# A hybrid decoder step on one core: two chunks of the sample's pages share one load of the queries, in four turned buffers, with a page ring of 14 places

## The chip, the cores and the metric

The kernel runs on one core of one Trainium2 chip. The metric is the device time of one execution, in microseconds (us). PE is TensorE, with its weight loads shown apart as PEld; DVE is VectorE, ACT is ScalarE, POOL is GpSimd, SP is SyncE. A small q behind an engine's name (SPq, ACTq) means its queue of instructions that issue DMAs.

## The reference

One layer of a decoder with 1024 prompt tokens and 8 sample tokens (one new token for each of 8 sequences). Both go through a mixer (attention on a compressed latent, beside a retention branch) and then through an expert layer that reads 128 rows of two tables for each token. The change touches only the sample's attention. Cut to it:

```python
kr_all  = concat([cache_krope[page_table], krope])          # 8 sequences x (4096 + 1) keys of 32
ckv_all = concat([cache_ckv[page_table], ckv])              # 8 sequences x (4096 + 1) keys of 256
s = (einsum('bqhc,bkc->bhqk', q_abs, ckv_all)
     + einsum('bqhr,bkr->bhqk', q_pe, kr_all)) * scale      # 8 heads, one query each
p = softmax(s)
o_lat = einsum('bhqk,bkc->bqhc', p, ckv_all)
```

The cache lies in pages of 128 keys, 32 pages for each of the 8 sequences, in an order that the page table gives.

## The kernel before

The program goes through nine fronts: t = 0 to 7 for the prompt's tiles of 128 tokens, and t = 8 (T) for the 8 sample tokens. Beside each front run the expert rows of the tile before it: POOL gathers one row of 1024 floats per token for each step (`pool_gathers`, L728) into a ring of 9 places. DVE takes the dot products of the u rows (L2148), every 16 of them become a set of coefficients `gcoef` (L2165), ACT turns each coefficient into a diagonal matrix `diags` (L2254), and PE adds up the v rows with two products of 512 columns (L1190), or DVE does (L2174). The function `beside` deals these expert steps out by hand-written shares: a front's generator yields, and so many pairs of steps follow. In the sample's attention 35 pairs are dealt over 65 yields, and each of those pairs is 8 PE instructions of 512 columns, two DVE dots and two ACT diagonals. I call such a pair an expert turn. Every engine has the same order of yields, and each one runs through its own program in order.

The sample's attention is a loop over the sequences b = 0 to 7 and, in each, over 8 chunks c = 0 to 7 of 4 pages (512 keys). I call one (b, c) a slot and number the chunks g = 8b + c. For a chunk:

- SP loads its 4 pages of 128 KB each (`load_pages`, L664), ACT issues the loads of the 4 small rope pages (`load_ropes`, L1623). They go to place g % PAGE_SLOTS of a ring of 16 places, which are spread over buffers that are idle by then (KV, wbuf, z, xr, uk).
- DVE turns the chunk (`turn`, L2087 and L2088): it transposes the page and its rope part in blocks of 32x32 into one of two buffers `turned`. In slot c it turns chunk c + 2, and waits for the scores of the chunk that held that buffer.
- PE makes the scores (`score`, L1107): nine products, each with its own 128x128 block of queries as weights (`qsc`, which lies in decays or state, and `qsc_rope` in knat) and 128 columns of the turned chunk. The profile shows two instructions for each fp32 product, so a chunk has 18.

One step behind, sequence b - 1 is finished during the first slots of b: PE transposes the maxima (slot 0, L1125), turns them into a column (slot 1, L1129), sums the exponentials (slot 2, L1133, L1134), multiplies the probabilities with all 32 pages (slot 3, `values`, L1141; it signals `s_pv` once per chunk, and only then is that chunk's place of the ring free), and turns the result (slot 4, L1153). In slot 6 comes the new key's score (L1116). DVE and ACT have their parts between them: `half_max`, `row_maxima` and `weights` on DVE, `exponents`, `scaled` and `turned_out` on ACT. In slot 7 ACT writes the next sequence's queries into `qsc` and `qsc_rope` (`stage_queries`, L1588, L1590), which the next slot 0 waits for.

Behind the attention come the blocks of the sample's other weights, 512 KB a load, in order on SP (`sp_blocks`, L566). From the block "rg" on they go round 10 places, the first 6 of which lie in KV on the ring's first places. `wait_w_free` says what each waits for.

## Time and profile before

| | us |
|---|---|
| median of 3 runs | 4161.53 |
| the three runs | 4161.53, 4172.78, 4159.66 |
| the profiled execution | 4134.78 |
| its span, from which the trace's times count | 4133.0 |
| the sample's attention in it, first score to last score | 3603.95 to 3912.9 |

The profiled execution is 0.64% below the median of the runs. Times of the trace are measured against its own 4134.78. The rows themselves stand in a section below.

### The profile page before, as it was taken

How to read it: one execution, taken by the hardware profiler on the slowest of the kernel's cores; microseconds unless marked ns; L12 is line 12 of the kernel's file. 1: busy time of each engine (PE TensorE's matmuls, PEld its weight loads, DVE VectorE, ACT ScalarE, POOL GpSimd, SP SyncE). 2: the span in 40 equal slices, each digit the busy share in tenths (PEclk: the TensorE clock that was granted, in tenths of full speed). 3: DMA queues.
4: the chain of work that ended last, by engine and by line, in shares of the span. 5: the costliest groups of instructions: out<-in, count | busy, mean ns of one | idle time of the engine just before them, and what ended most of it. 6: DMA issues, size and time to landing. Idle time of an engine off the chain costs nothing.

```text
span 4133.0 us, 39221 instructions
## 1 busy us (share of the span) xinstructions
PE 3237.0 (78%) x11253; PEld 1588.6 (38%) x11253; DVE 2704.7 (65%) x6214; ACT 742.9 (18%) x2277; POOL 2527.7 (61%) x2069
## 2 busy tenths in 40 slices
PE   7887877876889876877988777877888777599954
PEld 3334333432344332433444233423344333366622
DVE  2156667767777568766886577756875577556554
ACT  2112111220112111211122022211122120111121
POOL 0005766777667767776667677666767677445462
PEclk9998999988999999889999999999999997799987
DMA  5668999999999999999999999999999999999996
GB/s 181 219 219 304 398 393 397 359 395 389 397 375 389 402 402 338 368 399 398 398 367 403 402 380 358 386 401 391 386 384 399 391 371 331 326 311 365 348 356 246
DMA packets 576043, 1489.93 MB, mean 360 GB/s; under 512 B 90267, under 2 KB 147236, under 8 KB 575812
## 3 DMA queue, kind: packets, MB, share of 16 engines
q0 software_dynamic: 297216, 1082.26, 68.3%
q1 hardware_dynamic: 238514, 392.77, 26.5%
q10 hardware_dynamic: 40098, 12.39, 1.3%
q8 instruction: 92, 1.51, 0.2%
q14 instruction: 123, 1.00, 0.1%
HBM read 1477.01 MB, written 10.20 MB: 360 GB/s over the span
## 4 chain that ended last, share of the span: by engine, by line
PE 36%; DMA 25%; POOL 17%; DVE 11%; issue 8%; ACT 3%; ACTq 1%; SPq 0%; POOLq 0%; DVEq 0%
DMA rows<-in_peer_v_dram,pe_id 16%; POOL rows L728 16%; PE PS L1190 12%; PE PS L823 11%; DMA rows<-in_peer_u_dram,pe_id 3%; PE PS L1107 3%; DVE rows L2148 3%; PE PS L832 2%; DMA wbuf<-in_w_out_dram 2%; PE PS L788 1%; DMA wbuf<-in_peer_w_q_dram 1%; DVE xr L2174 1%; PE PS L968 1%; PE PS L948 1%; DMA wbuf<-in_w_in_dram 1%
## 5 line engine op out<-in xcount | busy, mean ns | idle before, releaser
L728 POOL DMA_INDIRECT rows<-in_peer_u_dram,pe_id x1024 | 1259.9, 1230 | 880.0 <-DVE pe_id L1953 297.4
L1190 PE MATMUL PS<-rows,diags 128*128 128x512 f32 x2544 | 1344.0, 660 | 484.0 <-DMA rows<-in_peer_v_dram,pe_id 443.7
L728 POOL DMA_INDIRECT rows<-in_peer_v_dram,pe_id x1024 | 1248.3, 1219 | 671.6 <-DVE dots L2148 377.8
L2148 DVE CUSTOM_DVE_ANT_0 rows<-rows,px 128x1024 f32<-128x1024 f32 x1024 | 1242.0, 1223 | 525.0 <-DMA rows<-in_peer_u_dram,pe_id 520.4
L1190 PEld LDWEIGHTS PS<-rows,diags 128*128 128x128 f32 x2544 | 485.8, 206 | 1132.4 <-issue 979.2
L823 PE MATMUL PS<-wbuf,xt 128*128 128x512 f32 (+1 forms) x1696 | 780.4, 595 | 73.5 <-DMA wbuf<-in_w_in_dram 31.3
L2174 DVE SCALAR_TENSOR_TENSOR xr<-rows,gcoef,xr 128x1024 f32<-128x1024 f32 x388 | 498.3, 1284 | 149.1 <-issue 135.4
L823 PEld LDWEIGHTS PS<-wbuf,xt 128*128 128x128 f32 x1696 | 320.1, 196 | 494.3 <-issue 347.2
L823 PE MATMUL PS<-wbuf,wide 128*128 128x512 f32 (+1 forms) x736 | 341.6, 606 | 35.2 <-ACT wide L1301 14.8
L2254 ACT ACTIVATE diags<-ident,gcoef 128x128 f32<-128x128 f32 x636 | 231.4, 399 | 218.6 <-PE PS L1190 100.6
L823 PEld LDWEIGHTS PS<-wbuf,wide 128*128 128x128 f32 x736 | 143.6, 200 | 215.9 <-issue 162.5
L788 PE MATMUL PS<-ident,WK 128*128 128x128 f32 x572 | 96.0, 311 | 91.3 <-DVE WK L1867 47.7
L832 PE MATMUL PS<-wbuf,KV 128*128 128x512 f32 (+1 forms) x352 | 156.0, 565 | 0.0
L788 PEld LDWEIGHTS PS<-ident,WK 128*128 128x128 f32 x572 | 78.4, 161 | 139.2 <-DVE WK L1867 56.1
L1290 ACT ACTIVATE z<-PS 128x512 f32<-128x512 f32 (+1 forms) x60 | 32.8, 567 | 469.9 <-PE PS L823 210.6
L968 PE MATMUL PS<-KV,WK 128*128 128x64 f32 x576 | 81.9, 290 | 29.9 <-ACT WK L1445 29.9
L1290 ACT ACTIVATE WK<-PS 128x512 f32<-128x512 f32 x42 | 25.1, 597 | 429.9 <-PE PS L823 280.0
L948 PE MATMUL PS<-KV,qt 96*128 96x512 f32 (+3 forms) x192 | 79.6, 525 | 27.3 <-DVE mx L1816 25.7
L832 PEld LDWEIGHTS PS<-wbuf,KV 128*128 128x128 f32 x352 | 65.7, 190 | 77.2 <-issue 77.2
L968 PEld LDWEIGHTS PS<-KV,WK 128*128 128x128 f32 x576 | 73.0, 200 | 45.9 <-ACT WK L1445 40.2
L1440 ACT ACTIVATE WK<-WK,nmx 128x128 f32<-128x128 f32 (+7 forms) x64 | 49.5, 774 | 206.3 <-DVE nmx L1820 206.3
L1859 DVE TENSOR_TENSOR xr<-PS,xr 128x512 f32<-128x512 f32 x16 | 11.1, 692 | 113.8 <-PE PS L823 113.8
(375 smaller groups left out, 2682.0 us busy)
## 6 DMA issues: line engine op xcount, KB each, us to landing
wbuf<-in_w_in_dram SPq DMA_DIRECT2D x274, 512.0 KB, 10.1
wbuf<-in_peer_w_q_dram SPq DMA_DIRECT2D x134, 512.0 KB, 12.1
wbuf<-in_w_ob_dram SPq DMA_DIRECT2D x66, 512.0 KB, 8.5
wbuf<-in_w_out_dram SPq DMA_DIRECT2D x66, 512.0 KB, 11.1
wbuf<-in_w_oa_dram SPq DMA_DIRECT2D x36, 512.0 KB, 8.1
rows<-in_peer_u_dram,pe_id POOLq DMA_INDIRECT x1028, 9.3
rows<-in_peer_v_dram,pe_id POOLq DMA_INDIRECT x1024, 9.3
KV<-in_cache_ckv_dram SPq DMA_DIRECT2D x128, 128.0 KB
```

The source lines that it names most:

```text
L728: pool.indirect_dma_start(row_slot(kind, n), None, a["peer_u" if kind == "u" else "peer_v"][0], bass.IndirectOffsetOnAxis(ap=pe_id[t % 2][ ...
L788: last = nc.tensor.transpose(b[0:m, k * n:(k + 1) * n], src, ident[0:n, 0:n])
L823: last = nc.tensor.matmul(bnk, lhs[:, (k0 + j) * P:(k0 + j + 1) * P], block_w[:, j * wd:(j + 1) * wd], start=(k0 + j == 0), stop=(n == n0 ...
L832: last = nc.tensor.matmul(other, next_lhs(t, k0 + j), block_w[:, j * wd:(j + 1) * wd], start=(k0 + j == 0), stop=(n == n0 + slots - 1 and ...
L948: last = nc.tensor.matmul(DD.bank(tj, "score", h)[:, i:i + w], qt[0:HD, h * P:(h + 1) * P], key_t[0:HD, h, i:i + w], start=True, stop=True)
L968: last = nc.tensor.matmul(bank[6][:, h * VH:(h + 1) * VH], pt[:, k * P:(k + 1) * P], value[:, k, h * VH:(h + 1) * VH], start=(k == 0), sto ...
L1107: last = nc.tensor.matmul(PS[:, at_:at_ + P], qsc[b % 2][:, k * P:(k + 1) * P] if k < 8 else qsc_rope[b % 2], blocks_of[:, k] if k < 8 els ...
L1190: last = nc.tensor.matmul(bank[3 + 4 * c], diag(n), row_slot("v", n)[:, c * 512:(c + 1) * 512], start=start, stop=stop)
L1290: return nc.scalar.activation(dst[:, at_:at_ + wd], b[:, 0:wd], func, scale=scale)
L2148: V.tensor_tensor_reduce(out=row, in0=row, in1=px[:, :], scale=1.0, scalar=0.0, op0=ALU.mult, op1=ALU.add, accum_out=dots[:, at_:at_ + 1]) ...
L2174: V.scalar_tensor_tensor(out=y[:, :], in0=row_slot("v", n), scalar=gcoef[:, g % 2 * TOPK + k:g % 2 * TOPK + k + 1], in1=y[:, :], op0=ALU.m ...
L2254: nc.scalar.activation(diag(n), ident[:, :], ACT.Copy, scale=gcoef[:, g % 2 * TOPK + k:g % 2 * TOPK + k + 1]).then_inc(diag_ready.sem, 1)
```

## The change

`score` runs in even slots only and makes two chunks at once: the same nine loads of queries, each followed by 256 columns instead of 128. For that the turned buffers hold two chunks each, and there are two of them (four chunks in all). The second takes the place of two chunks in KV and of 256 columns in knat, so the ring of pages has 14 places: 6 in KV, 4 in wbuf, 2 in z, one in xr, one in uk. DVE still turns chunk c + 2 in slot c, but waits for the scores of the pair that was there two pairs ago. Since 14 does not divide 64, the last chunks lie on other places than before, and the weight loads behind the attention wait for the value products of the chunk that lay there last. SP now brings 6 chunks instead of 8 in during the retention part ahead of the attention.

```diff
-        s_sc_filled = signal("s_sc_filled", NCH)
+        s_sc_filled = signal("s_sc_filled", NCH // 2)
@@ wait_w_free
-            elif deep_from <= n < deep_from + DEEP:
-                sp.wait_ge(s_pv.sem, NB * NCH - PAGE_SLOTS + n - deep_from + 1)
             elif deep_from <= n < deep_from + DEEP + WSLOTS:
-                sp.wait_ge(s_pv.sem, NB * NCH - 4)
+                sp.wait_ge(s_pv.sem, range(n - deep_from, NB * NCH, PAGE_SLOTS)[-1] + 1)
@@ page_at
-            home, i = ((KV, i) if i < NCH else (wbuf, i - NCH) if i < NCH + 4 else (z, i - NCH - 4) if i < NCH + 6
-                       else (xr[T % 2], 0) if i == NCH + 6 else (uk, 0))
+            home, i = ((KV, i) if i < DEEP else (wbuf, i - DEEP) if i < DEEP + 4 else (z, i - DEEP - 4) if i < DEEP + 6
+                       else (xr[T % 2], 0) if i == DEEP + 6 else (uk, 0))
...
-        turned = [KV[:, VAT + 14 * P + i * 1152:VAT + 14 * P + (i + 1) * 1152] for i in range(2)]
+        turned = [KV[:, VAT + 14 * P:VAT + 14 * P + 8 * KVL], KV[:, DEEP * 4 * KVL:(DEEP + 2) * 4 * KVL]]
+        turned_rope = [KV[:, VAT + 14 * P + 8 * KVL:VAT + 14 * P + 8 * KVL + 2 * P], knat[:, 0:2 * P]]
@@ sp_sample
-                for c in range(NCH):
-                    if c * NB // NCH == b:
-                        load_pages(c)
+                if b < DEEP:
+                    load_pages(b)
...
-            for g in range(NCH, NB * NCH):
+            for g in range(DEEP, NB * NCH):
@@ score
-                s_turned.wait(pe, b, c + 1)
+                s_turned.wait(pe, b, c + 2)
...
-                blocks_of = turned[c % 2][:, 0:4 * KVL].rearrange("p (j k m) -> p k j m", j=4, m=32)
+                pair = c // 2 % 2
+                blocks_of = turned[pair].rearrange("p (j k m) -> p k j m", j=8, m=32)
...
-                        PS[:, at_:at_ + P], qsc[b % 2][:, k * P:(k + 1) * P] if k < 8 else qsc_rope[b % 2],
+                        PS[:, at_:at_ + 2 * P], qsc[b % 2][:, k * P:(k + 1) * P] if k < 8 else qsc_rope[b % 2],
@@ the loop over slots on PE
-                    score(b, c)
+                    if c % 2 == 0:
+                        score(b, c)
@@ turn, on DVE
-                s_sc_filled.wait(dve, 0, g - 1)
+                s_sc_filled.wait(dve, 0, g // 2 - 1)
-                V.transpose(turned[g % 2][:, 0:4 * KVL], page_at(g))
-                V.transpose(turned[g % 2][:, 4 * KVL:4 * KVL + P], krope_at(g)).then_inc(s_turned.sem, 1)
+                V.transpose(turned[g // 2 % 2][:, g % 2 * 4 * KVL:(g % 2 + 1) * 4 * KVL], page_at(g))
+                V.transpose(turned_rope[g // 2 % 2][:, g % 2 * P:(g % 2 + 1) * P], krope_at(g)).then_inc(s_turned.sem, 1)
@@
-PAGE_SLOTS = 16
+PAGE_SLOTS = 14
```

The order on PE at the start of sequence b = 1, slots 0 to 3, before. KV is the turned chunk; state and knat hold the queries; rows and diags are the expert turn; each row of L1107 is a product, with its columns last.

```order
L1107 MATMUL PS<-KV,state 128x128 [waits s_staged,s_turned]
L1107 MATMUL PS<-KV,state 128x128 x7
L1107 MATMUL PS<-KV,knat 128x128
L1125 MATMUL PS<-ident,mx 1x128 [waits s_max]
L1107 MATMUL PS<-KV,state 128x128 [waits s_turned]
L1107 MATMUL PS<-KV,state 128x128 x7
L1107 MATMUL PS<-KV,knat 128x128
L1129 MATMUL PS<-ident,rt 128x1 [waits s_rowm]
```

The same place in the changed program, where L1105, L1122 and L1126 are the lines that were L1107, L1125 and L1129:

```order
L1105 MATMUL PS<-KV,state 128x256 [waits s_staged,s_turned]
L1105 MATMUL PS<-KV,state 128x256 x7
L1105 MATMUL PS<-KV,knat 128x256
L1122 MATMUL PS<-ident,mx 1x128 [waits s_max]
L1126 MATMUL PS<-ident,rt 128x1 [waits s_rowm]
```

The chunk's scores that stood between the maxima's transposition and the column that waits for `s_rowm` now stand ahead of both. In the same way the value products (L1141, now L1138) follow the sums (L1133, L1134) with no scores between them.

The order on DVE in sequence b = 5, slots 4 to 6, before. The number behind `s_pages` is the place of the ring, L2148 is an expert dot, L2165 the coefficients.

```order
L2093 TENSOR_REDUCE nr<-PS 128x1 [waits s_sc_filled]
L2087 STREAM_TRANSPOSE KV<-xr 128x1024 [waits s_sc_filled,s_pages14]
L2088 STREAM_TRANSPOSE KV<-knat 128x128
L2148 ISA rows,dots<-rows,px 128x1024 [waits row_arrived6]
L2148 ISA dots 128x1
L2148 ISA rows,dots<-rows,px 128x1024 [waits row_arrived8]
L2148 ISA dots 128x1
L2162 SCALAR_TENSOR_TENSOR ga_<-gb_,dots 128x16 [waits weighted,gelu_tanh]
L2165 SCALAR_TENSOR_TENSOR gcoef<-ga_,pg 128x16 [waits v_dve_used,diag_ready,expert_steps]
L2087 STREAM_TRANSPOSE KV<-uk 128x1024 [waits s_sc_filled,s_pages15]
L2088 STREAM_TRANSPOSE KV<-knat 128x128
L2087 STREAM_TRANSPOSE KV<-KV 128x1024 [waits s_sc_filled,s_pages0]
```

The same place in the changed program (lines are 3 or 4 lower):

```order
L2089 TENSOR_REDUCE nr<-PS 128x1 [waits s_sc_filled]
L2083 STREAM_TRANSPOSE KV<-KV 128x1024 [waits s_sc_filled,s_pages4]
L2084 STREAM_TRANSPOSE knat<-KV 128x128
L2145 ISA rows,dots<-rows,px 128x1024 [waits row_arrived6]
L2145 ISA dots 128x1
L2145 ISA rows,dots<-rows,px 128x1024 [waits row_arrived8]
L2145 ISA dots 128x1
L2159 SCALAR_TENSOR_TENSOR ga_<-gb_,dots 128x16 [waits weighted,gelu_tanh]
L2162 SCALAR_TENSOR_TENSOR gcoef<-ga_,pg 128x16 [waits v_dve_used,diag_ready,expert_steps]
L2083 STREAM_TRANSPOSE KV<-KV 128x1024 [waits s_sc_filled,s_pages5]
L2084 STREAM_TRANSPOSE knat<-KV 128x128
L2083 STREAM_TRANSPOSE KV<-wbuf 128x1024 [waits s_sc_filled,s_pages6]
```

The order is the same. What moved are the places: the first two chunks turned here were loaded a whole round earlier in the ring of 16, and are the first two of the round that the last value products freed in the ring of 14.

## Rows read from the trace of the kernel before

**Rows 1.** The page: its head.

```profile
span 4133.0 us, 39221 instructions
```

**Rows 2.** Windows: us, busy PE, PEld, DVE, ACT, POOL; PEclk, DMA share, GB/s.

```profile
3602.00:3918.00 316.00, 300.59 (x2017) 213.12 (x2015) 196.12 (x360) 49.37 (x165) 155.23 (x138) 0.98 1.01 344
3930.00:3935.00 5.00, 5.00 (x22) 2.44 (x24) 3.79 (x7) 0.00 (x0) 1.01 (x1) 0.84 0.16 59
3940.00:3953.00 13.00, 0.30 (x1) 0.33 (x2) 2.52 (x3) 0.00 (x0) 9.95 (x11) 0.57 1.04 357
```

**Rows 3.** Waits, 3600 to 3926: who for whom, total us, times, longest.

```profile
DVE KV L2087 <- PE PS L1107: 101.2, 47, 9.4
...
PE PS L1107 <- ACT knat L1590: 6.2, 1, 6.2
...
PE PS L1107 <- issue: 5.2, 3, 3.8
...
PE PS L1107 <- DVE KV L2088: 2.5, 1, 2.5
```

**Rows 4.** The chain that ended last, 3810 to 3842: start us, us, what.

```profile
3813.70 2.01 PE PS L1107 x18
3815.71 3.59 PE PS L1141 x64
...
3827.94 0.31 PE PS L1116 x6
...
3830.45 3.44 PE PS L1190 x8
...
3838.36 3.16 PE PS L1107 x18
```

**Rows 5.** Timeline of PE: start us, us, instruction, idle before it and releaser.

```profile
3683.04 3.38 PE L1107 MATMUL PS<-KV,decays 128*128 128x128 f32 x16 [3.77 <-issue]
...
3706.94 0.51 PE L1153 MATMUL PS<-qt 128*128 128x8 f32 x4
...
3917.16 0.38 PE L1129 MATMUL PS<-ident,rt 1*128 1x1 f32 x2 [0.69 <-DVE rt L2103]
...
3920.40 2.73 PE L1141 MATMUL PS<-wbuf,WK 128*32 128x256 f32 x32 [0.49 <-DVE sums L2116]
```

**Rows 6.** Timeline of SP's queue, 3590 to 3930.

```profile
3816.48 26.79 SPq L664 DMA_DIRECT2D KV<-in_cache_ckv_dram  x32
...
3893.37 4.04 SPq L566 DMA_DIRECT2D KV<-in_w_in_dram  x6
3923.16 0.88 SPq L566 DMA_DIRECT2D wbuf<-in_w_in_dram  x2
```

**Rows 7.** SP's DMA queue: 3655.57:3670.57, 3815.71:3823.71, 3815.71:3825.71, 3856.32:3870.32; packets, MB.

```profile
q1 hardware_dynamic: 1730, 1.58, 30.6%
q1 hardware_dynamic: 600, 0.55, 20.5%
q1 hardware_dynamic: 1189, 1.09, 33.6%
q1 hardware_dynamic: 1167, 1.07, 23.3%
```

**Rows 8.** Timeline of DVE, around 3675 and 3825.

```profile
3673.93 1.25 DVE L2087 STREAM_TRANSPOSE KV<-KV 128x1024 f32<-128x1024 f32 x1 [1.07 <-PE PS L1107]
...
3822.16 1.25 DVE L2087 STREAM_TRANSPOSE KV<-xr 128x1024 f32<-128x1024 f32 x1 [4.33 <-PE PS L1107]
...
3825.98 0.17 DVE L2165 SCALAR_TENSOR_TENSOR gcoef<-ga_,pg 128x16 f32<-128x16 f32 x1
```

**Rows 9.** Timeline of ACT and its queue, 3815 to 3845.

```profile
3826.19 0.40 ACT L2254 ACTIVATE diags<-ident,gcoef 128x128 f32<-128x128 f32 x1 [2.45 <-DVE gcoef L2165]
...
3838.07 0.19 ACT L1590 ACTIVATE knat<-qb 32x8 f32<-32x8 f32 x1
```

**Rows 10.** Timeline of PE behind the attention.

```profile
3952.70 3.36 PE L1190 MATMUL PS<-rows,diags 128*128 128x512 f32 x4 [12.96 <-DMA rows<-in_peer_v_dram,pe_id]
```

More of the change, by code:

```diff
@@ L544, in w_arrived @@
             if i < DEEP:
-                return s_pages[i], 8 * 16 * (NB * NCH // PAGE_SLOTS) + 16 * (turn + 1)
+                return s_pages[i], 8 * 16 * len(range(i, NB * NCH, PAGE_SLOTS)) + 16 * (turn + 1)
             return w_in_s[i - DEEP], 16 * (turn + 1)
@@ L623, in page_at @@
             i = g % PAGE_SLOTS
-            home, i = ((KV, i) if i < NCH else (wbuf, i - NCH) if i < NCH + 4 else (z, i - NCH - 4) if i < NCH + 6
-                       else (xr[T % 2], 0) if i == NCH + 6 else (uk, 0))
+            home, i = ((KV, i) if i < DEEP else (wbuf, i - DEEP) if i < DEEP + 4 else (z, i - DEEP - 4) if i < DEEP + 6
+                       else (xr[T % 2], 0) if i == DEEP + 6 else (uk, 0))
             return home[:, i * 4 * KVL:(i + 1) * 4 * KVL]
-        turned = [KV[:, VAT + 14 * P + i * 1152:VAT + 14 * P + (i + 1) * 1152] for i in range(2)]
+        assert DEEP == 6 and PAGE_SLOTS == DEEP + 8
+        turned = [KV[:, VAT + 14 * P:VAT + 14 * P + 8 * KVL], KV[:, DEEP * 4 * KVL:(DEEP + 2) * 4 * KVL]]
+        turned_rope = [KV[:, VAT + 14 * P + 8 * KVL:VAT + 14 * P + 8 * KVL + 2 * P], knat[:, 0:2 * P]]
         def scores_at(b):
@@ L634, in krope_at @@
             i = g % PAGE_SLOTS
-            if i >= 14:
-                return knat[:, (i - 14) * 4 * ROPE:(i - 13) * 4 * ROPE]
             return KV[:, VAT + i * 4 * ROPE:VAT + (i + 1) * 4 * ROPE]
@@ L1107, in score @@
                     last = nc.tensor.matmul(
-                        PS[:, at_:at_ + P], qsc[b % 2][:, k * P:(k + 1) * P] if k < 8 else qsc_rope[b % 2],
-                        blocks_of[:, k] if k < 8 else turned[c % 2][:, 4 * KVL:4 * KVL + P],
-                        start=(k == 0), stop=(k == 8))
+                        PS[:, at_:at_ + 2 * P], qsc[b % 2][:, k * P:(k + 1) * P] if k < 8 else qsc_rope[b % 2],
+                        blocks_of[:, k] if k < 8 else turned_rope[pair], start=(k == 0), stop=(k == 8))
                 last.then_inc(s_sc_filled.sem, 1)
@@ L2085, in turn @@
                 dve.wait_ge(s_pages[g % PAGE_SLOTS], 8 * 16 * (g // PAGE_SLOTS + 1))
-                s_sc_filled.wait(dve, 0, g - 1)
-                V.transpose(turned[g % 2][:, 0:4 * KVL], page_at(g))
-                V.transpose(turned[g % 2][:, 4 * KVL:4 * KVL + P], krope_at(g)).then_inc(s_turned.sem, 1)
+                s_sc_filled.wait(dve, 0, g // 2 - 1)
+                V.transpose(turned[g // 2 % 2][:, g % 2 * 4 * KVL:(g % 2 + 1) * 4 * KVL], page_at(g))
+                V.transpose(turned_rope[g // 2 % 2][:, g % 2 * P:(g % 2 + 1) * P], krope_at(g)).then_inc(s_turned.sem, 1)
             def half_max(b, i):
-                s_sc_filled.wait(dve, b, 4 * (i + 1))
+                s_sc_filled.wait(dve, b, 2 * (i + 1))
                 at_ = scores_at(b) + i * 512
@@ L2119, in dve_sample @@
                 dve.wait_ge(s_state_stored[i], 16 * len(range(i, NB, 3)))
+            dve.wait_ge(ckv_stored, 32 * (T + 1))
             turn(0)
```

6 lines of the change are left out of this document (2 added, 4 removed).

## The prediction

> **What bounds the kernel now.** I read the page's head first [rows 1]: one profiled execution of 4134.78 us, with a span of 4133.0; the median of the runs, 4161.53, lies 26.75 above it. All terms are made against 4134.78 and the result is carried over to the median. Then the windows: the sample's attention, all that the change touches, takes some 316 us. PE is busy for 300.6 of them at a granted clock of 0.98, DVE for 196, ACT for 49, and the DMA engines read as full [rows 2]. So the stage is bound by PE's own work, and what the change can win there lies in that work and in 15 us of gaps. The waits show where these are: PE waited before its scores for ACT's staged queries (6.2), for "issue" (three times, 5.2 in all) and once under the name of a DVE turn (2.5) [rows 3]. In the timelines each of these stands at slot 0 of a sequence and ends when ACT has written the queries: the last one ends at 3838.36, ACT's last staging instruction at 3838.07 + 0.19 [rows 4, 9]. DVE, on the other hand, waits 101.2 us for scores, 47 times [rows 3]; it is ahead of PE, and that wait costs nothing so far.
>
> **The shared loads.** Before, the 18 instructions of a chunk take 2.01 us, 112 ns each, and the 8 of an expert turn with 512 columns 3.44, 430 ns each [rows 4]. A straight line through both is 6 ns + 0.828 ns a column, so 256 columns take 218 ns. The bounds: 215 (half of 430), and 224, four times the mean of 3.59 / 64, since the value products are 256 columns wide and four of them run side by side [rows 4]. A pair of chunks costs 36 x 112 ns = 4.02 us now and 18 x 218 ns = 3.92 then. That is 0.10 less, for 32 pairs 3.1 us (bounds: 4.8 less, 0.3 more). The weight loads saved, 18 in a pair, save no more than that, because PE hides them already: if a load stood beside its product, 512 columns and 128 columns could not both cost close to 0.83 ns a column.
>
> The Trainium skill speaks against this reading: its page "TensorE: Matmul & The Clock Gate", section "The mechanism", says that a weight load overlaps products in flight only where the row group differs, and here it never does. By that rule each saved load is time of PE; it is the third rival. This trace disagrees, by the 6 ns that are left beside 430.
>
> **Cover that is taken away.** In odd slots no scores stand any more between two dependent small steps. With such a chain bare, at the very end of the attention, PE waits 0.69 us for the maxima's row and 0.49 for the sums' reciprocal [rows 5]. The order of PE has no expert turn between slots 0 and 1 for b = 1, 4, 7, and none between slots 2 and 3 for b = 1, 3, 4, 7. There the wait is bare now: 3 x 0.69 + 4 x 0.49 = +4.0 us. Where an expert turn of 3.44 lies between, it covers them. The exponentials (slot 1 to 2) get a pair of 3.92 as cover in place of 2.01, and cost nothing.
>
> **The ring of 14.** The value products of sequence b - 1, in slot 3 of b, free 8 places. With 16 places the first chunk loaded after that is turned in slot 6; with 14 it is turned in slot 4 and the second in slot 5, and PE wants both in slot 6. Take b = 5. The value products start at 3815.71 [rows 4], and SP's first load follows at 3816.48 [rows 6]. A chunk is 4 x 128 KB = 0.52 MB; SP's queue had moved 0.55 MB after 8 us and 1.09 after 10 [rows 7], so the first chunk lands at about 3823.7 and the second at 3825.7. DVE now begins that turn at 3822.16 and has its coefficients 3.99 us later, at 3825.98 + 0.17 [rows 8]. Begun at 3823.7, it has them at 3827.7, 1.55 later, and the second turn (1.5 us) is done at 3829.2. PE makes the new key at 3827.94 and is ready at 3828.25 [rows 4], so it waits 1.0. Then it makes a pair (3.92) and an expert turn (3.44), and is at slot 0 of b = 6 at 3836.6. ACT is not: behind the wait for those coefficients (2.45 us at its first diagonal, 3826.19) come 12 rope issues, three diagonals and the staging, which ended at 3838.26 [rows 9], and now 1.55 later. PE starts 1.5 later than before; its own wait for the second chunk is hidden in that. The same layout, without coefficients, is at b = 2: there the 0.9 shows. PE asks 12.2 us after the value products begin: 4.1 for them, 3.92 for a pair, 3.44 for one expert turn, 0.7 for the small steps. The other five sequences have two expert turns there, which makes 15.7. The slowest of their rounds had both chunks after 14 us (1.07 MB, [rows 7]), which leaves 0.2 to pay. In sum +2.6 us. What is queued behind DVE's turn while it waits for a page are two expert dots and then POOL's gathers of rows; at 8 us this is 1.5 later than today's wait for PE lets them go.
>
> **What the looser turns give back.** At b = 1, slot 6, DVE's turn waited for the scores of the chunk ahead until 3673.93 [rows 8], with coefficients, ACT's ropes and the staging behind it, and PE then sat 3.77 us and made its next 16 instructions in 3.38 instead of 1.8, at a lower clock [rows 5]. In the new order the turn needs only scores of two slots before, and the third chunk of the round, which was in after 15 us (1.58 MB by 3670.57, [rows 7]): it can start 3.3 earlier. Less the +0.8 that b = 1 has lost by then (1.2 of bare waits, 0.4 of saved columns), the staging comes 2.5 earlier while PE comes 0.8 later. The gap shrinks by some 3.0, and with a gap under 1 us I take 1.0 of the lost clock back: -4.0. Two waits at slot 0 under 0.4 us go too: -0.7. The longest gap, 6.2 at the start of b = 1, stays. It ends when ACT has issued 32 rope loads, which DVE's turns don't hold; the 0.4 us that b = 0 saves end in it (+0.4).
>
> **The tail.** Six weight loads of 512 KB go out at 3893.37 now, the rest at 3923.16 [rows 6]. In the new program the first waits for the value products of chunk 56, and those products begin at 3920.40 [rows 5], so all ten start at about 3921.5: 3.1 MB come 28 us later. PE wants the first four from about 3935 on. 5.2 MB at the 357 GB/s of a full window take 14.7 us, to 3936, the first four 6 us, to 3928; and a window that was nearly idle (59 GB/s, 3930 to 3935) takes up 1.5 MB [rows 2]. What is left over pushes the gathers for which PE waits 12.96 us until 3952.7 [rows 10]. I take +1.0; bounds 0 and 8.7 (3.1 MB at 357 GB/s on the chain).
>
> **Sum.** -3.1 + 4.0 + 2.6 - 4.0 - 0.7 + 0.4 + 1.0 = +0.2 us: no change. On the median that is 4162.
>
> **Rivals.**
> (1) Faster: the gaps close. If freeing DVE brings ACT's staging forward everywhere, the 13.9 us of waits go [rows 3], with 1.6 of low clock at each of two, and 3.1 of columns, while rope pacing doesn't bind: about -20, or 4142. For it: 101 us of DVE waiting for scores. Against: at b = 1 ACT is held by its own 32 issues and at b = 6 by a turn that the smaller ring makes later. It decides beyond 12.5 us, so the 6.2 of b = 1 would have to go as well. 0.15.
> (2) Slower: the pages come late at every sequence. PE holds out until 12.2 (b = 2, 5) or 15.7 us after the value products begin, and the second chunk has to be turned by then (1.5). If the second chunk lands at 18 us, because DVE's freed dots let more gathers go at the same time, PE waits 3.8 five times and 7.3 twice, 34 us, and some clock: 4197. It decides from a landing at about 15.5 us on (12.5 in sum). For it: rates between 1.07 MB in 14 us and 1.09 in 10 with a DMA share of 1.01 [rows 2, 7]. 0.13.
> (3) Faster: weight loads are not hidden. 8 columns behind a 128x128 load cost at most 0.51 / 4 = 128 ns [rows 5], and 576 loads saved, 18 in each of 32 pairs, would make up to -74, about 4088. Against: 430 ns for 512 columns. 0.03. This is the rule cited above as a mechanism of this kernel.
> (4) Slower: the weights behind the attention come 8 to 28 us late on PE's path, since POOL's gathers queue behind them: 8.7 to 28 more, about 4178. It decides if more than 12.5 of the 28 show. 0.09, half of it within the bound.
>
> **Numbers.** My forecast has 0.60 and lies within 0.3% (12.5 us), which is about what a measurement of this kernel can tell from no change. With half of (4): same 0.64; faster 0.15 + 0.03 = 0.18; slower 0.13 + 0.05 = 0.18. The range leaves out (3), the far half of (1) and the far half of (2) and (4): 4142 to 4186.
>
> **What would show it.** Right: score rows of 256 columns, 18 instructions in 3.9 us; a wait before L1126 at b = 1, 4, 7; the wait at the start of b = 1 as long as before; DVE's turns waiting for DMA in slots 4 and 5 and no longer 101 us for PE; the end of the attention within 4 us of 3926. Wrong: a wait of PE for turns of more than 3 us in slot 6 of most sequences (2); all slot 0 gaps gone (1); 18 score instructions well under 3.87 us (3); a wait of PE for weights of block "rg" (4).

## The result, and the profile after

The changed kernel took 4174.84 us (median of 19 runs, 4156.77 to 4185.26), the kernel before 4163.31 beside it (19 runs, 4144.0 to 4179.23). The ratio is 1.0027, with a 95% interval of 1.0014 to 1.0040. A second comparison of the same two (the run e10 below) gave 1.0035 [1.0018, 1.0051]. So the change costs some 11 to 15 us. That is within 0.3% the first time and just over it the second. The ratios, here and below, are those of the recorded comparisons; the quotient of the two medians printed beside one can differ from it by up to 0.2%, so I read no order out of differences of that size.

The two first profiles overstate this: 4134.78 before and 4162.56 after differ by 27.8. The first profile of before was of an execution well under its median, and a second one (e9) shows where: the attention took 309.0 us in the first, 321.8 in the second. I read the sizes from the second profiles where I give both, and the mechanisms from both. Every profile is of one execution.

The page's head of the changed kernel, which answers to [rows 1]; 1154 instructions fewer, 576 of them products and 576 weight loads:

```profile
span 4160.7 us, 38067 instructions
```

Who waits for whom in the changed kernel's attention, as in [rows 3]: total us, times, longest.

```profile
DVE KV L2083 <- DMA KV<-in_cache_ckv_dram: 26.4, 10, 5.7
PE PS L1105 <- issue: 19.3, 12, 3.5
DVE KV L2083 <- DMA wbuf<-in_cache_ckv_dram: 15.6, 4, 6.0
DVE KV L2083 <- DMA xr<-in_cache_ckv_dram: 12.6, 3, 6.2
PE PS L1105 <- ACT knat L1588: 9.6, 1, 9.6
DVE KV L2083 <- DMA uk<-in_cache_ckv_dram: 5.3, 1, 5.3
DVE KV L2083 <- PE PS L1105: 3.2, 2, 1.8
...
DVE KV L2083 <- DMA z<-in_cache_ckv_dram: 2.0, 2, 1.3
PE PS L1126 <- DVE rt L2099: 2.1, 3, 0.7
```

DVE's 101.2 us of waiting for PE are gone, down to 3.2; its turns now wait 61.9 us for pages. (In the second profile of before it is 73.1 us under PE's name, 24.7 under "remote" and 10.5 under "issue"; in that of the changed kernel 2.0 for PE and 62.1 for pages.) And PE waits more before its scores: 19.3 + 9.6 where it was 5.2 + 6.2 + 2.5.

The timeline of PE in the changed kernel shows the pair, then the places at which it waits:

```profile
3614.12 3.62 PE L1105 MATMUL PS<-KV,decays 128*128 128x256 f32 x16
3617.58 0.59 PE L1105 MATMUL PS<-knat 128*128 128x256 f32 x2
3618.01 3.60 PE L1188 MATMUL PS<-rows,diags 128*128 128x512 f32 x8
...
3646.30 6.61 PE L1105 MATMUL PS<-KV,state 128*128 128x256 f32 x16 [9.55 <-ACT knat L1588]
...
3654.13 0.38 PE L1126 MATMUL PS<-ident,rt 1*128 1x1 f32 x2 [0.69 <-DVE rt L2099]
...
3662.71 2.80 PE L1138 MATMUL PS<-KV,WK 128*32 128x256 f32 x48 [0.26 <-issue]
...
3689.43 5.38 PE L1105 MATMUL PS<-KV,decays 128*128 128x256 f32 x16 [3.30 <-issue]
...
3698.71 0.38 PE L1126 MATMUL PS<-ident,rt 1*128 1x1 f32 x2
3700.70 3.72 PE L1105 MATMUL PS<-KV,decays 128*128 128x256 f32 x16 [1.61 <-issue]
...
3849.20 3.72 PE L1105 MATMUL PS<-KV,state 128*128 128x256 f32 x16 [0.39 <-issue]
```

A pair takes 3.89 us (3614.12 to 3618.01) against 2 x 2.01 before: the sharing saves what it should. But the first scores of b = 1 wait 9.55 us instead of 6.2, and a wait stands at 3700.70 (slot 2 of b = 2; the same at b = 5 and 6) that has no counterpart before. Behind the four gaps of more than 3 us 16 instructions take 5.4 to 6.7 us instead of 3.7.

The stage as a whole, in the second profiles. First the kernel before, then the changed one: us, busy PE, PEld, DVE, ACT, POOL; PEclk, DMA share, GB/s.

```profile
3609.90:3931.70 321.80, 301.43 (x2005) 214.81 (x2004) 192.85 (x352) 48.87 (x162) 149.99 (x133) 0.97 0.98 330
```

```profile
3605.20:3941.60 336.40, 302.02 (x1427) 194.08 (x1426) 191.97 (x352) 48.89 (x162) 148.95 (x135) 0.95 0.93 312
```

The stage is 14.6 us longer. PE's idle time grew by 14.0 (20.4 to 34.4), its busy time by 0.6. I split that busy time further: over windows of 1 us, busy time times (1 - granted clock) is what the low clock took, and the rest is the work at full clock. In us, each of one execution:

| kernel | stage | idle | low clock | rest |
|---|---|---|---|---|
| before, first profile | 309.0 | 14.3 | 5.3 | 289.5 |
| before, second (e9) | 321.8 | 20.4 | 7.6 | 293.9 |
| e1, ring of 14 only | 333.0 | 27.8 | 12.6 | 292.6 |
| e2, four turned chunks | 328.8 | 29.1 | 6.2 | 293.5 |
| e3, pair, loads not shared | 341.2 | 35.9 | 14.8 | 290.6 |
| changed, first profile | 331.9 | 33.5 | 10.4 | 288.1 |
| changed, second (e10) | 336.4 | 34.4 | 15.0 | 287.1 |
| e5, before, early staging | 313.9 | 13.3 | 7.3 | 293.3 |
| e12, ring of 14, early staging | 319.3 | 18.3 | 5.7 | 295.3 |
| e6, changed, early staging | 318.2 | 23.9 | 6.4 | 287.9 |

So, by the second profiles, the changed kernel has some 6.8 us less work and pays 14.0 of idle time and 7.4 of low clock. Of the 6.8 only the 4.2 in the pairs belong to the change. The value products, which it does not touch, were busy for 29.8 us before and 26.4 after in this pair of profiles, and for 25.6 and 27.6 in the first pair, where the whole saving is 1.4. Apart from the stage, the second pair of profiles differs by -4.7 us (the attention begins earlier) and +2.3 (the tail).

Where PE's idle time stands matters for what follows. These are its waits in the stage by place, added up from the timelines, in us. Slot 0 is the first scores of a sequence and the transposition of the maxima behind them; the column is the small step of slot 1.

| kernel | slot 0 | column | scores of slot 2 | scores of slot 6 |
|---|---|---|---|---|
| before, first profile | 14.3 | 0 | 0 | 0 |
| before, second (e9) | 17.9 | 0.6 | 0 | 0 |
| e1, ring of 14 only | 21.3 | 5.3 | 0 | 0 |
| e2, four turned chunks | 22.3 | 4.0 | 0 | 0 |
| changed, first profile | 22.8 | 2.4 | 4.8 | 1.3 |
| changed, second (e10) | 22.1 | 2.0 | 6.4 | 2.5 |
| e5, before, early staging | 9.0 | 0.2 | 0 | 0 |
| e12, ring of 14, early staging | 10.3 | 0.2 | 0 | 0 |
| e6, changed, early staging | 0.6 | 5.7 | 10.2 | 1.7 |

Of the 14.0 us that the changed kernel is idle longer in the second profiles, 4.2 stand at slot 0 and 6.4 before the pair of slot 2. The low clock divides alike: 9.0 of its 15.0 us lie behind waits at slot 0 and 5.0 behind those at slot 2, where e9 has 6.3 behind slot 0 and none at slot 2. In the first pair of profiles slot 0 has the larger part, 8.5 us of idle time against 4.8 at slot 2. One execution each can't say which of the two weighs more.

### The profile page after: what moved, and what is told of

Read it like the earlier page. It is cut to its first block, busy times and chain, and to the rows that moved or that the text cites. A ratio compares the mean times of both kernels' runs of the same rounds, so it can differ in the third digit from the quotient of the medians.

```text
span 4160.7 us, 38067 instructions
## 1 busy us (share of the span) xinstructions
PE 3249.4 (78%) x10677; PEld 1573.6 (38%) x10677; DVE 2703.8 (65%) x6214; ACT 742.3 (18%) x2277; POOL 2502.2 (60%) x2069
## 3 DMA queue, kind: packets, MB, share of 16 engines
q1 hardware_dynamic: 238514, 392.77, 26.4%
q8 instruction: 88, 1.44, 0.1%
## 4 chain that ended last, share of the span: by engine, by line
PE 33%; DMA 25%; POOL 15%; issue 11%; DVE 10%; ACT 3%; ACTq 1%; another core or an unknown queue 1%; SPq 1%; POOLq 0%; DVEq 0%
DMA rows<-in_peer_v_dram,pe_id 15%; POOL rows L725 15%; PE PS L820 11%; PE PS L1188 10%; DMA rows<-in_peer_u_dram,pe_id 4%; PE PS L1105 2%; DVE rows L2145 2%; PE PS L829 2%; DMA wbuf<-in_peer_w_q_dram 2%; DMA wbuf<-in_w_in_dram 2%; PE PS L785 2%; PE PS L965 1%; DVE xr L2171 1%; PE PS L882 1%
## 5 line engine op out<-in xcount | busy, mean ns | idle before, releaser
L725 POOL DMA_INDIRECT rows<-in_peer_v_dram,pe_id x1024 | 1233.3, 1204 | 684.9 <-DVE dots L2145 377.1
L820 PE MATMUL PS<-wbuf,wide 128*128 128x512 f32 (+1 forms) x736 | 339.1, 602 | 30.9 <-ACT wide L1299 13.3
L945 PE MATMUL PS<-KV,qt 96*128 96x512 f32 (+3 forms) x192 | 82.3, 541 | 31.1 <-DVE mx L1812 22.8
L965 PE MATMUL PS<-KV,WK 128*128 128x64 f32 x576 | 81.6, 289 | 29.8 <-ACT WK L1443 26.0
L829 PEld LDWEIGHTS PS<-wbuf,KV 128*128 128x128 f32 x352 | 65.7, 190 | 77.1 <-issue 77.1
L1812 DVE CUSTOM_DVE_ANT_0 WK<-PS,WK 128x128 f32<-128x128 f32 (+7 forms) x64 | 48.2, 754 | 59.4 <-PE PS L945 49.8
```

What stands on the lines that cost most here:

```text
L725: pool.indirect_dma_start(row_slot(kind, n), None, a["peer_u" if kind == "u" else "peer_v"][0], bass.IndirectOffsetOnAxis(ap=pe_id[t % 2][ ...
L820: last = nc.tensor.matmul(bnk, lhs[:, (k0 + j) * P:(k0 + j + 1) * P], block_w[:, j * wd:(j + 1) * wd], start=(k0 + j == 0), stop=(n == n0 ...
L829: last = nc.tensor.matmul(other, next_lhs(t, k0 + j), block_w[:, j * wd:(j + 1) * wd], start=(k0 + j == 0), stop=(n == n0 + slots - 1 and ...
L945: last = nc.tensor.matmul(DD.bank(tj, "score", h)[:, i:i + w], qt[0:HD, h * P:(h + 1) * P], key_t[0:HD, h, i:i + w], start=True, stop=True)
L965: last = nc.tensor.matmul(bank[6][:, h * VH:(h + 1) * VH], pt[:, k * P:(k + 1) * P], value[:, k, h * VH:(h + 1) * VH], start=(k == 0), sto ...
```

## The experiments

Theory A: the ring of 14 with its late pages is the bulk of the cost. Theory B: the pairing and the order that it makes on PE are. The runs changed A on the way; what is left of both is told at the end. Each ratio is to the kernel before on the same chip.

**e1: the ring alone.** The kernel before, with `PAGE_SLOTS = 14`, its places and its weight waits.

```diff
-PAGE_SLOTS = 16
+PAGE_SLOTS = 14
...
-            home, i = ((KV, i) if i < NCH else (wbuf, i - NCH) if i < NCH + 4 else (z, i - NCH - 4) if i < NCH + 6
-                       else (xr[T % 2], 0) if i == NCH + 6 else (uk, 0))
+            home, i = ((KV, i) if i < DEEP else (wbuf, i - DEEP) if i < DEEP + 4 else (z, i - DEEP - 4) if i < DEEP + 6
+                       else (xr[T % 2], 0) if i == DEEP + 6 else (uk, 0))
```

> The kernel before with the ring of 14 places and its later weight loads alone: two turned buffers of one chunk, scores of 128 columns in every slot. Theory A (the ring is the cost: in the changed kernel's trace DVE's turns wait for pages, the third chunk of a round came 17.6 us after the value products instead of 15, and ACT's staging slid with the coefficients): DVE waits for DMA in slots 4 to 6 of every sequence, the gaps of PE at slot 0 are longer than in the kernel before by 5 us or more in sum with their low clock, ratio 1.002 to 1.004. Theory B (the cost is the pairing: small steps without scores between them): ratio 1.000, gaps at slot 0 as before.

Measured: 4162.73 us against 4154.13, ratio 1.0030 [1.0011, 1.0050]. The ring alone costs as much as the whole change, as far as these intervals can tell, and theory B's 1.000 is out. The trace bears out theory A only in part: DVE's turns waited for pages four times, 20.2 us in all, and not in every sequence, and PE's waits at slot 0 are 3.5 us above those of the kernel before in its second profile (21.3 and 17.9). Another 4.4 stand at one wait for the column of b = 7, and the low clock took 5.0 more.

**e2: four turned chunks, nothing shared.** The changed kernel with scores of 128 columns in each slot; a turn waits for the scores of four chunks before.

```diff
...
-                s_sc_filled.wait(dve, 0, g // 2 - 1)
+                s_sc_filled.wait(dve, 0, g - 3)
...
-                    if c % 2 == 0:
-                        score(b, c)
+                    score(b, c)
...
```

> Ring of 14 and four turned chunks, but scores of 128 columns chunk by chunk in every slot, so DVE may be three chunks ahead and every small step has its chunk of scores beside it again. Theory A: as the run with the ring alone, 1.002 to 1.004, since DVE waits for pages and not for PE. Theory B: faster than the changed kernel by the bare waits (3 x 1.61 + 3 x 0.69 + some 0.3, about 7 us or 0.17%), ratio about 1.000 to 1.001; no wait of 1.61 us before the scores of slot 2.

Measured: 4167.71, ratio 1.0023 [1.0004, 1.0042]. The 0.07% to e1 is far below what the intervals resolve, and by the medians e2 is the slower one, so these runs don't show that the looser turns give anything back. Nor does this run decide between the theories: the point lies in A's range, B's 1.001 in the interval. The wait of 1.61 us before slot 2 is gone, as B had it, but the column waits 1.64 and 1.49 at b = 2 and 3. In PE's timeline of this run the first wait of b = 1 has grown, where e1 had 2.93; the waits of slot 0 of all sequences come to 22.3 us here (10.53, 2.13, 0.56, 1.26, 3.07, 4.77) and 21.3 in e1 (2.93, 5.44, 0.69, 3.77, 3.83, 4.66). They moved and did not shrink.

```profile
3656.29 3.75 PE L1105 MATMUL PS<-KV,state 128*128 128x128 f32 x16 [10.53 <-ACT knat L1588]
```

**e3: the pair without the sharing.** The changed kernel with 2 x 9 products of 128 columns for each pair.

```diff
-                for k in range(9):
-                    last = nc.tensor.matmul(
-                        PS[:, at_:at_ + 2 * P], qsc[b % 2][:, k * P:(k + 1) * P] if k < 8 else qsc_rope[b % 2],
+                for half in range(2):
+                    for k in range(9):
+                        last = nc.tensor.matmul(
+                            PS[:, at_ + half * P:at_ + (half + 1) * P], qsc[b % 2][:, k * P:(k + 1) * P] if k < 8 else qsc_rope[b % 2],
...
```

> The changed kernel with its pairs, but 36 products of 128 columns in place of 18 of 256: only the sharing of the weight load is undone. If weight loads are hidden, as 430 ns for 512 columns says, a pair takes 4.02 us against 3.89 and the kernel is 4 us (0.1%) slower than the changed one, ratio 1.003 to 1.004. If loads are not hidden, more than 50 us slower than the changed kernel.

Measured: 4170.89, ratio 1.0044 [1.0027, 1.0061], 0.09 to 0.17% above the two comparisons of the changed kernel, 4 to 7 us, which the intervals don't resolve; the work at full clock is 2.5 to 3.5 us more. That is the size of the 3.1 forecast. Even the far ends of the intervals, 1.0061 and 1.0014, are only 20 us apart, so 74 is out.

**e4: slot 1's turn first.** The changed kernel, with the turn of chunk 8b + 3 ahead of `row_maxima` on DVE, so that the pair in slot 2 doesn't wait behind it.

```diff
+                    if b > 0 and c == 1:
+                        turn(b * NCH + c + 2)
...
-                    turn(b * NCH + c + 2)
+                    if b == 0 or c != 1:
+                        turn(b * NCH + c + 2)
```

> The changed kernel, but in slot 1 DVE turns its chunk ahead of the maxima's row, not behind it. Theory B: the three waits of 1.61 us before the scores of slot 2 (b = 2, 5, 6) go, 4.8 us, while PE may wait up to 1.5 longer at L1126 where no expert turn lies between slots 0 and 1 (b = 1, 4, 7); in sum 0 to 5 us faster than the changed kernel, ratio 1.0015 to 1.003. Theory A: no change at slot 0, where the staging still ends late.

Measured: 4173.92, ratio 1.0039 [1.0021, 1.0057]: no gain, where theory B had 1.0015 to 1.003. The 1.61 at slot 2 went, and the column of the maxima ahead of it waits instead, at four places (2.48 us at the fourth, b = 7), now that the turn stands in front of the maxima. At b = 3, whose column waits 3.09, that turn itself had waited 1.04 for its page, and the one before it 5.84:

```profile
3748.90 0.38 PE L1126 MATMUL PS<-ident,rt 1*128 1x1 f32 x2 [3.09 <-issue]
...
3790.64 0.38 PE L1126 MATMUL PS<-ident,rt 1*128 1x1 f32 x2 [3.43 <-DVE rt L2099]
...
3836.13 0.41 PE L1126 MATMUL PS<-ident,rt 1*128 1x1 f32 x2 [3.14 <-issue]
```

**e5 and e6: the queries staged early**, in the kernel before and in the changed one, the same line of ACT's program in both.

```diff
-                    if c == NCH - 1 and b + 1 < NB:
+                    if c == 2 and b + 1 < NB:
                         stage_queries(b + 1)
```

> The kernel before, with one line changed: ACT writes the next sequence's queries in slot 2 of a sequence instead of slot 7 (the queries lie in two buffers, and the one that is written is free from the last scores of the sequence before on). It asks whether the waits of PE at slot 0 are only the price of a late staging. Theory A (the ring is the cost, slot 0 is ACT's own order): the waits at slot 0 in the trace of before (6.2, 3.8, 2.5 and about 1.4 us) go with some 5 us of low clock, and nothing takes their place in the ring of 16: 12 to 19 us faster, ratio 0.9955 to 0.997. Theory B (slot 0 waits for whatever DVE and ACT have queued, the staging is just the last of it): the wait moves to DVE's turns or to diagonals of an expert turn, and the time gains under 5 us, ratio 0.999 to 1.000.

> The changed kernel with the same one line changed (queries staged in slot 2). Theory A: the staging's share of the waits goes (first wait 9.5 us, and those of 3.3, 3.5 and 3.2), but the turns behind late pages and the bare waits stay, so it gains 10 to 20 us on the changed kernel and stays 8 to 12 us (0.2 to 0.3%) above the kernel before with the same edit; against the kernel before as it is, ratio 0.998 to 1.001. Theory B (late pages hold ACT's diagonals and so the same wait ends one instruction earlier): it gains under 5 us, ratio 1.002 to 1.003.

Measured: e5 4155.84 against 4158.77, ratio 0.9981 [0.9966, 0.9997]; e6 4157.69, ratio 0.9985 [0.9968, 1.0002]. The edit is worth 0.19% in the kernel before, and 0.42 to 0.50% in the changed one, which is then 0.04% from the kernel before with the same edit (by the two intervals about 0.2% either way). That the edit is worth more in the changed kernel is just about clear of these errors. e5's gain lay between my two theories. e6's is theory A's in size, but A had it end 0.2 to 0.3% above e5, and it ended 0.04% above. The windows of the stage in e6 show its source beside the changed kernel above:

```profile
3615.70:3933.90 318.20, 294.31 (x1427) 190.05 (x1426) 192.05 (x352) 48.93 (x162) 148.50 (x133) 0.97 0.97 328
```

The idle time is 10.5 us less (34.4 to 23.9), the low clock 8.6 less, the work 0.8 more. The 32 rope loads ahead of the first staging's old place took 32.5 us to issue here as well (more on them under e10), and PE still did not wait for them at b = 1: so that wait hangs on the place of the staging. What is left of the idle time has another place than in e5. At slot 0 it is 0.6 us, at slot 2 it has grown to 10.2, and there the pair waits for a turn that waits for its page. PE and DVE at b = 5:

```profile
3821.51 6.08 PE L1105 MATMUL PS<-KV,state 128*128 128x256 f32 x16 [4.57 <-DVE knat L2084]
...
3820.01 1.25 DVE L2083 STREAM_TRANSPOSE KV<-KV 128x1024 f32<-128x1024 f32 x1 [2.88 <-DMA KV<-in_cache_ckv_dram]
```

**e7 and e8: a quarter of the page bytes**, in both kernels, which leaves out three quarters of each page from chunk 16 or 14 on.

```diff
-                    sp.dma_start(page_at(g)[:, k * KVL:(k + 1) * KVL],
-                                 a["cache_ckv"][0][ds(page, 1)].rearrange("o p c -> (o p) c")).then_inc(s_pages[g % PAGE_SLOTS], 16)
+                    wide_ = KVL if g < PAGE_SLOTS else KVL // 4
+                    sp.dma_start(page_at(g)[:, k * KVL:k * KVL + wide_],
+                                 a["cache_ckv"][0][ds(page, 1), :, 0:wide_].rearrange("o p c -> (o p) c")).then_inc(s_pages[g % PAGE_SLOTS], 16)
```

> Leaves out part of the data: from chunk 16 on only the first 64 of 256 columns of each page are loaded (32 KB instead of 128 KB a page), and the turns and products read what lies there. All instructions and waits stay, so it takes away the page traffic and leaves the order. The kernel before in this form is the base for the next run. Theory A and B both: DMA for pages is not its bound, so it gains only what POOL's gathers and ACT's rope issues gain from free DMA engines: ratio 0.995 to 0.999.

> The changed kernel with the same part left out (from chunk 14 on only 64 of 256 columns of each page are loaded). Theory A (late pages of the ring of 14 are the bulk of the cost): with pages that land in a quarter of the time the ring costs nothing, what stays is the saved columns (-3 to -4) against the bare waits and the unshielded chunk at slot 2 (+4 and +4.8) and a later load of the weights, so the two quarter forms lie within 0 to 8 us (0 to 0.2%) of each other, nearer than the two full ones, and DVE's waits for page DMA fall from 26 us to under 5. Theory B (the pairing and its order are the bulk): the difference stays at 11 us or more (0.27% and up).

Measured: e7 4161.09, ratio 0.9986 [0.9969, 1.0002]; e8 4162.35, ratio 0.9999 [0.9982, 1.0016]. They lie 0.13% apart, 5 us, which is what theory A gave, but the intervals are too wide to exclude B's 11. DVE's waits for pages in e8 fell to 43.9 us in sum, not to under 5:

```profile
DVE KV L2084 <- DMA KV<-in_cache_ckv_dram: 14.0, 6, 5.1
DVE KV L2084 <- DMA wbuf<-in_cache_ckv_dram: 10.2, 5, 5.4
DVE KV L2084 <- DMA xr<-in_cache_ckv_dram: 8.5, 3, 3.2
DVE KV L2084 <- DMA z<-in_cache_ckv_dram: 8.1, 4, 2.8
DVE KV L2084 <- DMA uk<-in_cache_ckv_dram: 3.1, 1, 3.1
```

A quarter of the bytes left 71% of the wait in this execution, so here bytes were the smaller part of a page's lateness.

**e9 and e10: both kernels again**, for their second profiles.

> The kernel before, unchanged, for a second profile of it: the first one was of an execution 28 us under its own median, and the attention in it took 309.0 us. If that execution was an ordinary one inside the attention and lucky elsewhere, the stage takes 309 +- 3 again; if it was lucky inside the attention, the stage takes 315 to 325 here, and the 23 us by which the first profile of the changed kernel is longer in the stage (331.9) shrink to the 11.5 us that the timed runs show. Ratio 1.000.

> The changed kernel, unchanged, beside the other kernels of this call, and a second profile of it. Ratio 1.001 to 1.004. Theory A and B alike: the waits of PE at slot 0, at slot 2 (1.61 us for b = 2, 5, 6) and at L1126 stand at the same places as in its first profile.

Measured: e9 4156.46, ratio 0.9993 [0.9975, 1.0010]; e10 4173.04, ratio 1.0035 [1.0018, 1.0051]. The stage took 321.8 and 336.4 us: inside the attention, too, the first profile of before was of a fast execution. e10 repeats the 1.61 at slot 2 for b = 2 and 6, and has 2.60 at b = 5.

The second profiles also show what stands ahead of the staging that ends the first long wait. ACT issues 32 rope loads ahead of it. The timeline of ACT's queue, the kernel before, second profile:

```profile
3608.57 5.91 ACTq L1623 DMA_DIRECT2D KV<-in_cache_krope_dram  x8
...
3616.37 5.15 ACTq L1623 DMA_DIRECT2D KV<-in_cache_krope_dram  x8
...
3623.11 5.57 ACTq L1623 DMA_DIRECT2D KV<-in_cache_krope_dram  x8
...
3630.27 7.38 ACTq L1623 DMA_DIRECT2D knat<-in_cache_krope_dram  x8
```

and the changed kernel, second profile:

```profile
3603.83 7.97 ACTq L1619 DMA_DIRECT2D KV<-in_cache_krope_dram  x8
...
3613.68 5.79 ACTq L1619 DMA_DIRECT2D KV<-in_cache_krope_dram  x8
...
3621.05 11.51 ACTq L1619 DMA_DIRECT2D KV<-in_cache_krope_dram  x8
...
3634.15 9.60 ACTq L1619 DMA_DIRECT2D KV<-in_cache_krope_dram  x8
```

24.0 us of issuing against 34.9. The profiles fall into two groups: 24.0 to 31.1 us in the five with two turned chunks and a late staging (both of before, e1, e7, e11), 33.9 to 34.9 in the six with four (e2, e3, e4, e8, both of the changed kernel), where PE's first wait is 8.5 to 10.5 us. What differs beside it is POOL's queue, q0, in 30 us from 3608 on (before, second profile) and from 3604 on (changed, second profile): packets, MB, share of the 16 engines. q1 is SP's queue and q10 ACT's.

```profile
q0 software_dynamic: 2095, 7.62, 66.3%
q1 hardware_dynamic: 3285, 2.99, 30.8%
q10 hardware_dynamic: 3493, 0.40, 9.5%
```

```profile
q0 software_dynamic: 2505, 9.14, 79.3%
q1 hardware_dynamic: 2627, 1.93, 20.0%
q10 hardware_dynamic: 2272, 0.26, 6.0%
```

With four turned chunks DVE no longer waits for scores, and POOL gathers a fifth more in the same time, while SP's pages and ACT's ropes get less of the engines. That DVE frees rows sooner, and that the gathers are what slows the ropes, is the reading that fits the two groups; no run held the gathers back alone. Group by group it does not hold: the changed kernel's second eight ropes were issued in 5.79 us with 77.1% of the engines' time at q0, the third eight in 11.51 with 74.9%. So the cause of the slow issues stays open.

**e11: the late weights alone.** The kernel before, in which the first six weight loads behind the attention wait for the last value products too.

```diff
-                sp.wait_ge(s_pv.sem, NB * NCH - PAGE_SLOTS + n - deep_from + 1)
+                sp.wait_ge(s_pv.sem, NB * NCH - 7 + n - deep_from)
```

> The kernel before (ring of 16, two turned buffers) in which the first six weight loads behind the attention wait for the last value products too, as in the changed kernel: they go out some 28 us later. Theory A (the pages of the ring cost inside the attention, the tail next to nothing): -1 to +3 us, ratio 0.9997 to 1.0008. Theory C (late weights push the gathers that PE waits for behind the attention, and are a good part of the cost): +5 us or more, ratio 1.0012 and up.

Measured: 4158.48 against 4159.15, ratio 0.9998 [0.9982, 1.0014]. The loads went out at 3947.49, in one burst, and PE's long wait behind the attention was 12.78 us, as in [rows 10]. The tail is no part of the cost that can be measured.

**e12: the ring of 14 with the early staging.** e1's kernel with the line of e5.

> The kernel before with the ring of 14 and its late weights alone (scores for each slot, two turned buffers), and the next sequence's queries staged in slot 2 instead of slot 7. Staging early gave the kernel before 8 us (0.9981) and the changed kernel 17 us (0.9985 after 1.0027). Theory A1 (a late page costs because coefficients, diagonals and at last the staging wait behind DVE's turn, and slot 0 with its low clock pays): with the staging out of that queue this kernel gains 12 us or more on the ring of 14 alone (1.0030) and lands at 0.998 to 1.000, with the kernel before that stages early. Theory A2 (late pages hold the scores of slot 6 themselves): it gains no more than the kernel before did, 8 us, and stays at 1.001 and up.

Measured: 4150.67, ratio 0.9984 [0.9964, 1.0003]. The ring alone had 1.0030; with the staging out of slot 7 it stands beside e5 (0.9981), to some 0.2% either way. Theory A2's 1.001 lies outside the interval, and the gain is A1's: in this kernel, whose scores go chunk by chunk, the late page itself costs nothing that can be measured once the staging doesn't stand behind it. How much of the 0.46% between e1 and e12 belongs to the ring, when the same edit is worth 0.19% without it, is not resolved.

**What is left of the theories.** The ring alone costs 0.30%, with four turned chunks it is 0.23%, with the pairs and the sharing 0.27 to 0.35%: what is added to the ring changes the sum by less than the error. The early staging shows what makes the loss count. Between the two kernels with the late staging (e9, e10) the stage is 14.6 us longer: +14.0 idle, +7.4 low clock, -6.8 work. Between the two with the early one (e5, e6) it is 4.3 longer: +10.6 idle, -0.9 low clock, -5.4 work. In the timed runs the difference goes from 0.27 to 0.35% down to 0.04%. With the early staging the changed kernel no longer pays at slot 0 (0.6 us idle, no low clock behind it), while the kernel before still does (9.0 and 4.6, where PE waits for the maxima).

Theory A is right in that the ring alone costs as much as all of it, and in that the cost goes with a late staging. Theory B's price is real too, and an early staging doesn't take it away: slot 2 and the column are 15.9 us idle in e6, with 5.2 of low clock behind them, and what e6 saves at slot 0 and in work pays for most of that. That late turns, coefficients and diagonals hold the staging back is how ACT's order reads, but in e1 the waits at slot 0 are only 3.5 us above e9's; how the ring alone comes to its 0.30% is in part open. The fastest of these kernels don't need the change: e5, e6 and e12 cannot be told from each other, and e5 is the kernel before with one line changed.

## Why the prediction came out, and where its steps failed

The time was within the range and the ratio close to none, but the terms of the sum (+0.2 against +11.2 and +14.6 measured, by the two ratios) were right only in part. That it came out is partly luck: the prediction allowed 12.5 us for "no change", and the two comparisons lie on either side of that.

- **The shared loads, -3.1.** Right: 3.89 us a pair against the 3.92 worked out, -4.2 for 32 pairs. The third rival, -74 for unhidden weight loads, is out: e3 takes the sharing alone away and pays 4 to 7 us, or nothing. The Trainium skill's page "TensorE: Matmul & The Clock Gate", section "The mechanism", has a weight load beside running products only where the row group differs, and these runs disagree with that: by it e3 would have lost up to 74 us to the changed kernel. The same section also lets PE pull a load ahead that goes to the background weight buffer, which is what these runs would fit.
- **Bare waits, +4.0.** Right in place and a little too high: the column waited 0.69, 0.68 and 0.69 at b = 1, 4 and 7, as forecast, the value products 0.26 at b = 1, 3, 4 and 7 where I had 0.49, in sum 3.1. But I priced cover only for the small steps. The pair in slot 2 needs the turn of slot 1, and that turn stands on DVE behind the column of the maxima. Where no expert turn lies between slots 1 and 2, PE waits 1.61. The sum has no term for this; of the step from slot 1 to slot 2 the prediction says only that the exponentials "cost nothing". DVE in the changed kernel:

```profile
3696.01 0.18 DVE L2103 TENSOR_TENSOR rt<-rt 1x32 f32<-1x32 f32 x1
3699.13 0.16 DVE L2105 TENSOR_SCALAR nmx<-PS 128x1 f32<-128x1 f32 x1 [2.94 <-issue]
3699.21 1.25 DVE L2083 STREAM_TRANSPOSE KV<-KV 128x1024 f32<-128x1024 f32 x1
```

  PE's column began at 3698.71, `nmx` followed at 3699.13 and the turn behind it, and PE went on at 3700.70: three such waits, 4.8 us (5.8 in e10). Before, slot 2 needed only chunk 8b + 2, turned a slot earlier.
- **The ring of 14, +2.6.** Right and small at slot 6: b = 5 waited 0.39 and 1.39 in the two profiles (1.0 forecast), b = 2 waited 0.16 and 1.10 (0.9), and b = 6 waited 0.76 and nothing (0.2 for all others). The 1.5 that I carried on to slot 0 of b = 6 did not show in full: 3.16 and 3.17 there, after 2.47 and 2.93 before. As a price of the ring, though, the term is too small. e1, the ring alone, costs 0.30%. Its waits at slot 0 of b = 4 and 6, 3.77 and 4.66, each follow a turn that waited for its page and stand against 1.77 and 2.93 in e9; its others (2.93, 5.44, 0.69, 3.83) differ from e9's (2.12, 5.54, 0.77, 4.08) by under 1 us, though a turn of b = 2 had waited 7.54 us for its page.
- **The give-back, -4.0 and -0.7.** This step failed. It had the third chunk of a round on place 15 us after the value products; in the changed kernel those began at 3662.71, and the turn waited for its page until 3680.31, 17.6 later:

```profile
3680.31 1.25 DVE L2083 STREAM_TRANSPOSE KV<-KV 128x1024 f32<-128x1024 f32 x1 [5.04 <-DMA KV<-in_cache_ckv_dram]
```

  Counted from the value products the staging ended nearly as late as before (26.6 us behind them, 27.4 before), where I had it 3.3 earlier. PE waited 3.30 (3.77 before), and its 16 instructions took 5.38 instead of 3.7, so no clock came back either. I had taken the landing of a page from a count of MB. SP's queue in the changed kernel, 15.0 and 17.6 us from the value products on:

```profile
q1 hardware_dynamic: 1617, 1.48, 29.1%
q1 hardware_dynamic: 2061, 1.89, 31.7%
```

  The queue moved nearly as much in 15 us as it had before (1.58). But three chunks are 1.57 MB, and 1.89 had moved when the third could be turned. A count of MB takes in parts of the loads behind, and tells too early when a certain one is complete.
- **The start of b = 1, +0.4.** Failed: the 32 ropes ahead of the staging took 34.9 us to issue in both profiles of the changed kernel, and 31.1 and 24.0 in those of before. The wait went to 9.55 and 9.54 us. That DVE doesn't hold the ropes is true of the order; whether it sets their pace through the gathers is argued above and not shown.
- **The low clock.** I gave 1.0 back; it took 7.4 more in the second profiles and 5.1 in the first. Behind the first wait a whole pair is made slowly: 6.6 us instead of 3.7 behind the wait of 9.5. This is the largest term that the sum had with the wrong sign.
- **The tail, +1.0.** Within the error, and rival (4) with it: 0.9998 [0.9982, 1.0014] for e11.
- **The rivals.** (2) was the nearest in mechanism, late pages beside more gathers, but wrong in place: PE paid little in slot 6, 1.3 and 2.5 us, and more at slots 0 and 2. Its own condition was a little off as well: a second chunk that lands at 15.0 us already makes 2 x 4.3 + 5 x 0.8 = 12.6, not one at 15.5. Where the second chunk's turn waited for its page in the first profile of the changed kernel, it began 11.7 to 15.2 us behind the value products. (1) was right in one half, that staging is what slot 0 waits for (e5, e6), and wrong in that freeing DVE brings it forward.
- **The signs.** Of the five for "right" three came: the pair in 3.9 us, the column's wait at b = 1, 4 and 7, and DVE's turns waiting for pages and no longer for PE. Two did not: the wait at the start of b = 1 was to stay as it was and grew by 3.3 us, and the attention was to end within 4 us of 3926 and ended at 3952.

## What to carry to other kernels

When an engine is freed from a wait, look at the queue behind it for what it will issue sooner and whose transfers those may crowd; here taking 98 us of waiting for PE from DVE gained nothing, and went with more gathers and slower DMA issues of another engine. A small step that releases the next stage (the queries' staging) should stand as early in its engine's order as its buffer allows; at the end of the order it collects the delays ahead of it. And when two steps are merged, ask of each operand at which slot its last half is made, and what stands ahead of it on the engine that makes it.

## What the runs showed of the hardware

- The issue of one small rope DMA took 0.64 us in the fastest of the groups shown (5.15 us for 8) and 1.44 at the slowest (11.51 for 8), with the DMA engines full in both. Over all 32 the slower pace went with the larger share of the gathers (79% and 66%), group by group it did not. In the slowest group ACT's queue moved 1016 packets while 8 loads of 128 rows were issued, so the issues kept the pace of the transfers.
- Pages of a quarter of the size, with as many rows each, kept 71% of the time for which DVE waited for them (43.9 of 61.9 us, one execution each).
- With several loads of 128 KB under way on SP's queue, a count of MB told too early when a certain one was complete: 1.89 MB had moved when the third 0.52 MB could be used.
- One gap of 9.5 us costs PE another 2.9 behind it: 16 instructions of 256 columns took 6.60 us against 3.72 at full clock. A gap of 1.61 was followed by 3.72 at b = 2 in the first profile of the changed kernel and by 5.41 in the second.
- Two executions of one kernel, 22 us apart, differed by 12.8 us inside the attention, of them 6.1 idle, 2.3 low clock and 4.4 other work; most of the last stood in the value products, busy for 25.6 us in the shorter and 29.8 in the longer one, where short "issue" waits (0.81, 0.48, 0.38) broke them up. Its cause stays open.
